# Hyena transforms on one core: GpSimd out of the stage, the skip folded into a filter tap, one division by both norms, channel halves interleaved

**Profile.** How to read it: one execution, slowest core, us unless ns; L and a number is a source line. 1 busy time by engine, 2 the same in 40 slices (tenths; PEclk the granted TensorE clock), 3 DMA queues, 4 the chain that set the end, 5 groups by cost and what they waited for, 6 DMA issues and landing times. The chain is left out here.

```text
span 4314.9 us, 83978 instructions
## 1 busy us (share of the span) xinstructions
PE 3852.2 (89%) x35190; PEld 3285.9 (76%) x35190; DVE 1850.3 (43%) x3274; ACT 1453.9 (34%) x3109; POOL 762.8 (18%) x561
## 2 busy tenths in 40 slices
PE   7999999998999996599999687589978889999998
PEld 2789888777889994489999366468966678888886
DVE  3323344555533125655555577853124451111234
ACT  2111177555521114533333510052125652212133
POOL 0000065110100293133333432310000000000001
PEclk9999999999999997799999688799989999999999
DMA  8223453200522475622222611052242221111121
GB/s 350 73 84 121 115 107 73 53 20 22 214 71 97 140 237 209 222 62 55 72 63 50 198 48 38 17 199 77 98 154 72 97 103 49 49 49 49 37 91 72
DMA packets 293363, 431.99 MB, mean 100 GB/s; under 512 B 76740, under 2 KB 216613, under 8 KB 288720
## 3 DMA queue, kind: packets, MB, share of 16 engines
q1 hardware_dynamic: 292728, 421.94, 30.9%
q10 hardware_dynamic: 288, 5.07, 0.3%
HBM read 307.90 MB, written 124.03 MB: 100 GB/s over the span
## 5 line engine op out<-in xcount | busy, mean ns | idle before, releaser
L416 PE MATMUL g_acc<-g_wh,l_x_high 128*128 128x320 f32 (+5 forms) x1824 | 589.9, 323 | 10.8 <-DVE g_o L464 5.5
L416 PE MATMUL g_acc<-g_wl,l_x_high 128*128 128x320 f32 (+5 forms) x1824 | 588.1, 322 | 0.0
L416 PE MATMUL g_acc<-g_wh,l_x_low 128*128 128x320 f32 (+5 forms) x1824 | 588.1, 322 | 0.0
L416 PEld LDWEIGHTS g_acc<-g_wh,l_x_high 128*128 128x128 f32 x1824 | 344.8, 189 | 17.8 <-DVE g_wl L54 5.9
L416 PEld LDWEIGHTS g_acc<-g_wl,l_x_high 128*128 128x128 f32 x1824 | 345.4, 189 | 2.8
L416 PEld LDWEIGHTS g_acc<-g_wh,l_x_low 128*128 128x128 f32 x1824 | 344.8, 189 | 2.3
L440 ACT COPY g_o<-g_acc 128x320 f32<-128x320 f32 (+6 forms) x120 | 54.6, 455 | 766.7 <-PE g_acc L416 722.7
L464 DVE COPY g_o<-g_acc 128x320 f32<-128x320 f32 (+6 forms) x120 | 62.7, 524 | 572.4 <-PE g_acc L416 533.5
L3262 PE MATMUL ffi_acc<-l4a_x_high,ffi_wh 128*128 128x512 f32 x704 | 273.9, 389 | 0.9 <-DVE ffi_wl L54 0.9
L3262 PE MATMUL ffi_acc<-l4a_x_low,ffi_wh 128*128 128x512 f32 x704 | 273.9, 389 | 0.0
L3262 PE MATMUL ffi_acc<-l4a_x_high,ffi_wl 128*128 128x512 f32 x704 | 273.9, 389 | 0.0
(11 more groups left out here) (516 smaller groups left out, 9232.9 us busy)
## 6 DMA issues: line engine op xcount, KB each, us to landing
scan_F<-s_FE SPq DMA_DIRECT2D x160, 192.0 KB, 3.9
s_FE<-feat_f SPq DMA_DIRECT2D x10, 2304.0 KB, 7.8
l4a_first_w<-in_w_ffn_in SPq DMA_DIRECT2D x44, 512.0 KB, 3.8
g_cu<-s_U SPq DMA_DIRECT2D x24, 768.0 KB
pj_o<-s_O SPq DMA_DIRECT2D x26, 512.0 KB, 4.6
front_w<-in_attn_ada_w SPq DMA_DIRECT2D x8, 1536.0 KB, 12.1
front_w<-in_rec_ada_w SPq DMA_DIRECT2D x8, 1536.0 KB, 12.6
g_wr<-in_w_ffn_out SPq DMA_DIRECT2D x44, 256.0 KB, 2.8
```

The lines of the kernel that those rows point to most:

```text
L416: mm = pe.matmul(acc[r][:, 0:it["n"]], left, right, start=(k == 0 and q == 0), stop=(k == kt - 1 and q == 2))
```

**Starting point.**

| what | us |
|---|---|
| median time | 4317.28 |
| the profiled execution's own time | 4316.79 |
| its span in the trace | 4314.9 |
| transforms stage: first DMA issue to the next stage's first | 2508.48 to 2807.40 |
| TensorE matmuls of the stage: filters (L2428), signal (L2419), inverse (L2438) | 87.4 + 59.7 + 59.2 |
| VectorE, addition of the product (L2569), both forms, 8 in all | 13.3 + 13.2 |
| VectorE, folds from YR (L2571 and L2572), 8 each | 18.1 and 9.8 |
| VectorE, third multiply (L2565), both forms, 8 in all | 13.5 + 13.5 |
| VectorE, one unfold of z, then of a filter (starts at 2542.31, 2547.60, 2551.52) | 5.29, 3.92 |
| GpSimd in the stage: L2492, L2493, L2496 (4 each), L2476 (8) | 21.7, 21.4, 21.0, 26.1 |
| last VectorE addition, start and length | 2803.04, 0.69 |
| reciprocal of both norms (L2596) | 6.55 |

**Reference program.**

```python
def hyena_filters(L, w1, b1, w2, b2, w3, b3):
    ...
    fwd, bwd = taps[:, 0], taps[:, 1]
    kern = jnp.concatenate([fwd[:1] + bwd[:1], fwd[1:], jnp.zeros_like(fwd[:1]), bwd[:0:-1]], axis=0)
    kern = kern.astype(jnp.float32)
    return kern * lax.rsqrt(jnp.sum(kern * kern, axis=0, keepdims=True))

def fft_long_conv(z, kern, skip):
    L = z.shape[1]
    zf = jnp.fft.rfft(z.astype(jnp.float32), n=2 * L, axis=1)
    kf = jnp.fft.rfft(kern, n=2 * L, axis=0)
    y = jnp.fft.irfft(zf * kf[None], n=2 * L, axis=1)[:, :L]
    return (y + z * skip).astype(z.dtype)

def hyena_operator(u, short_taps, kern, skip):
    v, x1, x2 = split_cols(centred_conv3(u, short_taps), (HY_WIDTH, HY_WIDTH, HY_WIDTH))
    z = v
    for o, gate in enumerate((x1, x2)):
        z = gate * fft_long_conv(z, kern[:, o], skip[o])
    return z
```

**Modification.** GpSimd takes no part in the transforms. `skip` times the norm is added to the tap at time 0 of the unscaled filter, so that the convolution itself brings the skip; the product of both norms is divided out once, in the gate of the second round. VectorE does all four multiplies of a product, and a gate writes z straight from PSUM. The inverse transforms and the second round's groups of the two channel halves alternate in the list `GROUPS`. The inverse matrices `G` and the spectra `K1` lie in other parts of `pm`, so `G` is loaded after the fourth group.

```diff
-ZK = [("z", 0, 0), ("k0", 0, 0), ("z", 0, 1), ("k0", 0, 1), ("z", 1, 0), ("k0", 1, 0), ("z", 1, 1), ("k0", 1, 1), ("k1", 0, 0), ("k1", 0, 1),
-      ("back", 0, 0), ("back", 1, 0), ("z", 0, 0), ("z", 0, 1), ("k1", 1, 0), ("k1", 1, 1), ("z", 1, 0), ("z", 1, 1), ("back", 0, 1), ("back", 1, 1)]
-
-
-def hyena_transforms(nc, ap, HX, z, pm, rk, Fm, f_in, O):
+GROUPS = [("z", 0, 0), ("k0", 0, 0), ("z", 0, 1), ("k0", 0, 1), ("z", 1, 0), ("k0", 1, 0), ("back", 0, 0), ("z", 1, 1), ("k0", 1, 1),
+          ("k1", 0, 0), ("z", 0, 0), ("back", 1, 0), ("k1", 0, 1), ("z", 0, 1),
+          ("k1", 1, 0), ("z", 1, 0), ("back", 0, 1), ("k1", 1, 1), ("z", 1, 1), ("back", 1, 1)]
+
+
+def hyena_transforms(nc, ap, HX, z, pm, norm, Fm, f_in, O):
...
-        t = [st.sb(f"t{b}", [P, 2, HALF]) for b in range(2)]
+        skip = st.sb("skip", [1, 2, HW])
+        rk = st.sb("rk", [P, HW])
...
+        G = [flat(pm[:, s, 0, 0, :, :]).rearrange("p (r j c m) -> p r j c m", r=4, j=2, c=2) for s in range(2)]
+        K1 = [[flat(pm[:, j, o, h, :, :]).rearrange("p (c g d) -> p c g d", c=2, g=4) for j in range(2)] for o, h in ((0, 1), (1, 0))]
...
+        def outputs(n):
+
+            return 4 * sum(GROUPS[i][0] == "back" for i in range(n + 1))
+
+        def products(n):
+
+            _, h, o = GROUPS[n]
+            ends = [m for m in z_unit if GROUPS[m][1] == h][2 * o + 1]
+            return sum(m <= ends for m in z_unit)
...
-                sp.dma_start(skip[:, :, :], ap["hy_skip"][0].partition_broadcast(P)).then_inc(skip_in, 16)
+                sp.dma_start(skip[:, :, :], ap["hy_skip"][0].unsqueeze(0)).then_inc(skip_in, 16)
...
+                sp.wait_ge(made, 4 * place["k0", 0, 1, 0] + 4)
                 for q in range(2):
-                    sp.dma_start(G[:, q, :, :, :, :], ap["idft"][q]).then_inc(g_in[q], 16)
+                    sp.dma_start(G[q], ap["idft"][q]).then_inc(g_in[q], 16)
                 for h in range(2):
-                    sp.wait_ge(z_out, 4 * h + 4)
+                    sp.wait_ge(z_out, outputs(place["back", h, 0, 0]))
                     load_x(1, h)
...
+                        if ("z", h, a) in GROUPS[:n]:
+                            pe.wait_ge(z_out, outputs(place["back", h, 0, 0]))
                         z_group(bank[n % 2], h, a)
                     elif what == "back":
-                        if n == 10:
+                        if a == 0 and h == 0:
                             for q in range(2):
                                 pe.wait_ge(g_in[q], 16)
-                        pe.wait_ge(y_ready, 4 * a + 2 * h + 2)
+                        pe.wait_ge(y_ready, products(n))
                         back_group(bank[n % 2], h)
                     else:
+                        if n == 1:
+                            pe.wait_ge(skipped, 1)
...
-            @block.gpsimd
-            def _(pool):
-                link = Linked(pool, pseq)
-
-                def cross(i, K):
-                    pool.wait_ge(first, i + 1)
...
-                def keep(o, h):
-                    pool.wait_ge(made, 4 * last_z[o, h] + 4)
-                    link(pool.tensor_tensor(steps(z, h), steps(z, h), both(skip, o, h), ALU.mult))
-                    link(pool.tensor_tensor(steps(z, h), steps(z, h), steps(x, h), ALU.mult))
-
-                def scale(o, h):
-                    link(pool.tensor_tensor(steps(x, h), steps(x, h), both(rk, o, h), ALU.mult))
-                    pool.sem_inc(prepared, 1)
-
...
-                def product(i, K, h, j):
+                def product(K, h, j):
                     R, I, KR, KI = Z[:, 0, :, :], Z[:, 1, :, :], K[:, 0, :, :], K[:, 1, :, :]
-                    dve.tensor_tensor(YR[:, :, :], R, KR, ALU.mult).then_inc(first, 1)
+                    dve.tensor_tensor(YR[:, :, :], R, KR, ALU.mult).then_inc(seq, 1)
                     dve.tensor_tensor(KR, I, KR, ALU.mult).then_inc(seq, 1)
+                    dve.tensor_tensor(I, I, KI, ALU.mult).then_inc(seq, 1)
+                    dve.tensor_tensor(R, R, KI, ALU.mult).then_inc(seq, 1)
+                    link.n += 4
+                    dve.wait_ge(seq, link.n - 1)
+                    dve.tensor_tensor(YR[:, :, :], YR[:, :, :], I, ALU.subtract).then_inc(seq, 1)
                     link.n += 1
-                    link(dve.tensor_tensor(I, I, KI, ALU.mult))
-                    dve.wait_ge(first, i + 1)
-                    link(dve.tensor_tensor(YR[:, :, :], YR[:, :, :], I, ALU.subtract))
-                    dve.wait_ge(crossed, i + 1)
+                    dve.wait_ge(seq, link.n - 1)
                     link(dve.tensor_tensor(KR, KR, R, ALU.add))
...
-                def finish(n, o, h):
-                    dve.wait_ge(prepared, 2 * o + h + 1)
+                def gate(n):
+                    _, h, o = GROUPS[n]
+                    dve.wait_ge(x_in[h], 32 * (o + 1))
+                    if o:
+                        xs = x[:, :, :, :].rearrange("p q r d -> p (q r) d")[:, :, hs(h)]
+                        link(dve.tensor_tensor(xs, xs, rk[:, hs(h)].unsqueeze(1).to_broadcast([P, 8, HALF]), ALU.mult))
                     for b in range(4):
                         q, r = b // 2, 2 * (b % 2)
                         dve.wait_ge(made, 4 * n + b + 1)
-                        link(dve.tensor_tensor(t[b % 2][:, :, :], bank[n % 2][:, b, :, :], x[:, q, r:r + 2, hs(h)], ALU.mult))
-                        if b == 3:
-                            dve.sem_inc(taken, 1)
-                        dve.tensor_tensor(z[:, q, r:r + 2, hs(h)], z[:, q, r:r + 2, hs(h)], t[b % 2][:, :, :], ALU.add).then_inc(z_out, 1)
-                        dve.wait_ge(z_out, 8 * o + 4 * h + b + 1)
-
-                dve.reciprocal(rk[:, :, :], rk[:, :, :]).then_inc(inverted, 1)
-                for i, (h, j) in enumerate(((0, 0), (0, 1), (1, 0), (1, 1))):
-                    unfold(2 * i, Z[:, :, :, :])
-                    unfold(2 * i + 1, K0[:, :, :, :])
-                    product(i, K0[:, :, :, :], h, j)
-                for j in range(2):
-                    unfold(8 + j, K1[0][j])
-                for h in range(2):
-                    finish(10 + h, 0, h)
-                for j in range(2):
-                    unfold(12 + j, Z[:, :, :, :])
-                    product(4 + j, K1[0][j], 0, j)
-                for j in range(2):
-                    unfold(14 + j, K1[1][j])
-                for j in range(2):
-                    unfold(16 + j, Z[:, :, :, :])
-                    product(6 + j, K1[1][j], 1, j)
-                for h in range(2):
-                    finish(18 + h, 1, h)
+                        dve.tensor_tensor(z[:, q, r:r + 2, hs(h)], bank[n % 2][:, b, :, :], x[:, q, r:r + 2, hs(h)], ALU.mult).then_inc(z_out, 1)
+                    dve.wait_ge(z_out, outputs(n))
+                    dve.sem_inc(taken, 1)
+
+                tap = pm[0:1, 0, :, :, 0, :]
+                dve.wait_ge(skip_in, 16)
+                link(dve.tensor_tensor(skip[:, :, :], skip[:, :, :], norm[0:1, :, :], ALU.mult))
+                dve.tensor_tensor(tap, tap, skip[:, :, :].rearrange("p o (h d) -> p o h d", h=2), ALU.add).then_inc(skipped, 1)
+                link(dve.tensor_tensor(rk[:, :], norm[:, 0, :], norm[:, 1, :], ALU.mult))
+                link(dve.reciprocal(rk[:, :], rk[:, :]))
+                for n, (what, h, a) in enumerate(GROUPS):
+                    if what == "z":
+                        second = ("z", h, a) in GROUPS[:n]
+                        unfold(n, Z[:, :, :, :])
+                        if second:
+                            product(K1[h][a], h, a)
+                    elif what == "k0":
+                        unfold(n, K0[:, :, :, :])
+                        product(K0[:, :, :, :], h, a)
+                    elif what == "k1":
+                        unfold(n, K1[h][a])
+                    else:
+                        gate(n)


 def hyena_constants():
```

More of the change, by code:

```diff
@@ L2089, in hyena_stage @@
         Fm = st.sb("F", [P, 2, 10, 2, P])
-        rk = st.sb("rk", [P, 2, HW])
+        norm = st.sb("norm", [P, 2, HW])
         f_in = [st.sem(f"f_in{j}") for j in range(2)]
@@ L2093, in hyena_stage, with hyena_filters @@
             pm = sr.sb("pm", [P, 2, 2, 2, LT, HALF], side="right")
-            hyena_filters(nc, ap, HID, HX, z, pm, rk, Fm, f_in, FE, YS, O)
-            hyena_transforms(nc, ap, HX, z, pm, rk, Fm, f_in, O)
-def hyena_filters(nc, ap, HID, HX, z, pm, rk, Fm, f_in, FE, Y, O):
+            hyena_filters(nc, ap, HID, HX, z, pm, norm, Fm, f_in, FE, YS, O)
+            hyena_transforms(nc, ap, HX, z, pm, norm, Fm, f_in, O)
+def hyena_filters(nc, ap, HID, HX, z, pm, norm, Fm, f_in, FE, Y, O):
     GN_EPS = 64e-5
@@ L2290, in _ @@
                 act.wait_ge(sums, LT)
-                nc.scalar.activation(rk[:, :, :].rearrange("p o d -> p (o d)"), pn[:, :], ACT.Sqrt, scale=0.5).then_inc(root, 1)
+                nc.scalar.activation(norm[:, :, :].rearrange("p o d -> p (o d)"), pn[:, :], ACT.Sqrt, scale=0.5).then_inc(root, 1)
```

(72 more changed lines are left out.)

**Estimate beforehand.** VectorE was taken to pace most of the transforms stage, TensorE only around the inverse transforms. The stage's terms summed to 227 to 230 us, some 70 us off, giving 4248 us, 8 times in 10 between 4239 and 4260.

**After the run.** Change in run time: -1.6%.

The changed kernel takes 4246.61 us (median of four runs, 4244.56 to 4250.67); before it is 4316.17 us (four runs, 4313.36 to 4317.47). The ratio is 0.9841, 95% interval 0.9824 to 0.9858: 69.6 us off. The span of its profiled execution is 4243.1 us.

The account below looks back on a forecast made before the run.

Parts of the forecast that it names:

- slow starts: Transforms stage: TensorE starting at its slow clock could add 5 us to the stage's sum.
- The stretched operations: Transforms stage: VectorE operations stretched beside GpSimd exceed undisturbed lengths by 67.6 us; a product falls from 13.6 to 12.3 us.
- The walk through the new order: Transforms stage: products, unfolds, gates, head, waits, last inverse transform and ends sum to 227 to 230 us, some 70 us off.
- The head: Start of the transforms stage: skip's load, two ops on one partition and half the reciprocal, 9.2 us.
- The last inverse transform with its gate: Late in the transforms stage: stays bare, at the lower clock at first after 16 us of idle, 16.5 us.
- VectorE's waits for TensorE ahead of it: Transforms stage: VectorE waits 15 us for TensorE, at the filter group after a gate and the second z groups.
- the waits before the change: Transforms stage before: VectorE waits for TensorE only around the inverse transforms, 21.7 us of idle before the gating lines.
- The interleaving: Transforms stage: three of the four inverse transforms hide behind the other half's products; the last stays bare.
- The other side: Transforms stage: each group waits for the unfold before it, stage 414 us, kernel 4432 us; chance of slower 0.01.

**Why the prediction was right, and where its terms were off.**

The forecast was 4248 us with a range of 4239 to 4260; 4246.61 us were measured. The mechanism was right. That the time came out within 1.4 us is in part luck: the stage came out 1.9 us above the upper end of the sum forecast for it (inside the 5 us allowed on top for slow starts), while the rest of the kernel, which the change leaves alone, came out 2.6 us shorter by the medians, less than the 6 us by which runs of one kernel spread.

**Main cause.** VectorE paces the stage, and its operations stood still beside GpSimd's passes. Before, GpSimd made twelve passes over half of the signal or of the gate (128x2048 elements, 5.34 us each) and one multiply of each of the eight products. By VectorE's lengths before, the passes stretched twelve operations by 50.4 us in all, and the multiplies stretched eight by 17.2. The changed kernel has no GpSimd instruction in the stage; VectorE's busy time there falls from 253.9 to 186.7 us and the stage from 298.9 to 231.9 us. Put back into the changed kernel, twelve passes of 128x2048 elements that nobody waits for cost 42.9 us of stage, and the kernel took 4285.66 us. That is the larger part of the 67.0 us. The multiply of each product on GpSimd, put back alone, costs 4.5 us, and the old order of the groups 7.0 us. The remaining 12.6 us weren't tried alone, nor whether the three costs add up when they are put back together. The passes put back, of 4.43 us each, stretched VectorE's operations by 40.8 us where those of before did by 50.4; by that difference some 10 us of the 12.6 would be theirs, which is an estimate. The change also took 16 additions of the kept signal from VectorE (11.1 us) and gave it two passes over the gate (4.6 us); no run shows what this is worth alone.

The Trainium skill's page "SBUF — State Buffer", section "SBUF: two separate sides", says that the port pair VectorE and GpSimd share is "an exclusive lock, not a bandwidth split", taken by a VectorE operation with two SBUF inputs against a GpSimd operation that reads SBUF. The traces agree: VectorE's operation takes 4.62 us beside a pass of 4.43 us, on 128 partitions and on one, and 1.23 us where it had started before the pass.

**The stretched operations.** The forecast put the time by which VectorE's operations were stretched beside GpSimd at 67.6 us, and expected them at their plain length without it. After, the operations take 1.22 us (1024 elements), 0.69 us (512) and 2.29 us for a pass over x, against 2.3 forecast; a product, from its first multiply to the next unfold, takes 12.33 us against 12.3. This step held.

**The walk through the new order.** The forecast added the stage up from its products, unfolds, gates, waits and ends. It gave 227 to 230 us; 231.9 were measured. Three terms were off by little. The head, up to the first unfold, was put at 9.2 us and took 7.9 (first unfold at 2515.07 us): skip's load was there 1.4 us after its issue. The last inverse transform with its gate was put at 16.5 us and took 17.5. VectorE's waits for TensorE ahead of it were put at 15 us and are 19.6 (8.3 + 6.2 + 5.1), the term that missed by most; the longest is 5.1 us, for the filter group behind the first inverse transform. The forecast had also read the waits before the change as lying only around the inverse transforms (21.7 us): 6.7 and 4.6 us more lay at unfolds of the signal and of a filter.

**The slow starts of TensorE.** The forecast allowed up to 5 us for them. The granted clock (last column but two) in stretches of the changed kernel, at the start of the first inverse transform, in its rest, in the second, at the start of the third, and at the start and in the rest of the last one:

```profile
2564.00:2570.00 6.00, 5.96 (x15) 4.85 (x16) 5.73 (x6) 0.00 (x0) 0.00 (x0) 0.53 0.00 0
2570.00:2580.90 10.90, 10.90 (x52) 9.59 (x51) 10.59 (x13) 0.00 (x0) 0.00 (x0) 1.00 0.00 1
...
2616.90:2631.00 14.10, 14.06 (x65) 12.41 (x66) 13.61 (x16) 0.00 (x0) 0.00 (x0) 1.00 0.00 0
2668.40:2672.00 3.60, 3.60 (x9) 2.85 (x10) 3.33 (x6) 0.00 (x0) 0.00 (x0) 0.53 0.02 5
...
2717.70:2725.00 7.30, 7.27 (x21) 6.01 (x22) 2.96 (x2) 0.00 (x0) 0.00 (x0) 0.62 0.01 2
2725.00:2734.00 9.00, 9.00 (x43) 7.92 (x43) 1.38 (x2) 0.00 (x0) 0.00 (x0) 1.00 0.25 87
```

The first inverse transform begins after 4.0 us of idle, is granted 0.53 in its first 6 us, about the lower of the two levels (1.2 and 2.4 GHz), and takes 16.8 us. The second one, which began after 1.55 us of idle and was granted 1.00, took 14.1; the third, after 2.84 us of idle, 15.8; the last, after 16.3, 16.8. So the first and the third are 4.4 us longer together than two like the second, and VectorE's longest wait, 5.1 us, lies behind the first. How much of this the stage would get back at the full clock wasn't tried.

**The interleaving.** The new order lets inverse transforms of one half of the channels run beside products of the other. The forecast said that this hides three of the four, with no price of its own. It does hide them: VectorE waits for the results of an inverse transform 12.5 us in all, and all of it at the last one. But with the old order and GpSimd idle the stage took 238.9 us and the kernel 4250.33, so this is 7.0 us and not the main reason for the gain. VectorE's waits for TensorE are 32.6 us before the change, 38.6 with the passes gone and the old order, and 32.1 with the new one: the order takes back what the shorter work of VectorE lays bare.

**The other side.** The way to a slower kernel was that groups and unfolds take turns on the two banks, 414 us for the stage. TensorE is busy in 202.1 of the 231.9 us and VectorE in 186.7, so at least 156.8 us of their work lie side by side.

**What to carry to other kernels.**

Where VectorE paces a stage, count a GpSimd elementwise pass as time taken from VectorE, not as free work: here a pass of 4.43 us took 3.40 us, beside operations with two inputs in SBUF (no other kind stood beside a pass in this stage). Look in the timeline for VectorE operations that take as long as the GpSimd instruction beside them, and compare with the same operation elsewhere. Work that algebra can fold away (a skip as a filter tap, two divisions as one) need not be moved to GpSimd: of the twelve passes here two were left, of 2.29 us each on VectorE. Before crediting a new order of the work, run the new work in the old order: here that showed 7.0 of 67.0 us, where the pacing engine's waits before and after the whole change, 32.6 and 32.1 us, show nothing of it.

**What the runs showed of the hardware that had not been expected.**

A GpSimd pass over one partition takes as long as over 128 (18.00 and 18.01 us for four) and holds up VectorE as long. Of passes issued back to back each lets one VectorE operation through, so four passes stretched four operations to 4.62 us each and the fifth not at all. The lengths of GpSimd's instructions in a profile are rough, but VectorE's say the same: the starts of the stretched operations lie 4.54 us apart. What such a pass took from VectorE was 3.40 us here. In the kernel before it was about 4.2 us, for an operation of 1024 elements (1.22 us when plain) and for one of 512 (0.69 us) alike:

```profile
2616.64 5.43 DVE L2569 TENSOR_TENSOR hyt_K<-hyt_K,hyt_Z 128x1024 f32<-128x1024 f32 x1
2622.10 4.87 DVE L2571 TENSOR_TENSOR hyt_Z<-hyt_YR 128x512 f32<-128x512 f32 x1
```
